# The running maximum of an mLSTM, spread over the partitions by a product of the rounded type

**Profiler page.** How to read it: one execution, slowest core, us unless ns; L and a number is a source line. 1 busy time by engine, 2 the same in 40 slices (tenths; PEclk the granted TensorE clock), 3 DMA queues, 4 the chain that set the end, 5 groups by cost and what they waited for, 6 DMA issues and landing times. The chain is left out here.

```text
span 3469.3 us, 50368 instructions
## 1 busy us (share of the span) xinstructions
PE 3298.5 (95%) x19060; PEld 2669.0 (77%) x19060; DVE 1795.9 (52%) x2674; ACT 1185.9 (34%) x1774; POOL 1098.1 (32%) x547
## 2 busy tenths in 40 slices
PE   5999999899999999997999998999999979999998
PEld 4888567788888888885677576787888847688886
DVE  2859444513368243244787555127433466677634
ACT  2233334531244122123242344324322364422223
POOL 2423001332232322322342003443444324344442
PEclk8999999999999999998999998999999989999999
DMA  6222154022221222221222340332333321233332
GB/s 181 65 56 58 43 160 140 11 62 60 62 67 55 62 63 65 61 61 44 73 72 54 102 129 22 88 97 85 91 92 92 97 60 57 71 97 91 94 94 79
DMA packets 549132, 270.16 MB, mean 78 GB/s; under 512 B 55922, under 2 KB 547146, under 8 KB 548827
## 3 DMA queue, kind: packets, MB, share of 16 engines
q1 hardware_dynamic: 547330, 267.20, 27.2%
q10 hardware_dynamic: 889, 0.30, 0.0%
q0 software_dynamic: 736, 0.17, 0.0%
HBM read 265.50 MB, written 2.10 MB: 77 GB/s over the span
## 5 line engine op out<-in xcount | busy, mean ns | idle before, releaser
L374 POOL TENSOR_TENSOR weights_low<-weight_ring,weights_high 128x1024 fp32r<-128x1024 f32 (+1 forms) x408 | 978.0, 2398 | 1800.2 <-ACT weights_high L365 1799.8
L365 ACT ACTIVATE weights_high<-weight_ring 128x1024 fp32r<-128x1024 f32 (+1 forms) x408 | 410.2, 1006 | 1246.2 <-PE ps L475 1212.8
L470 PE MATMUL ps<-u_high,weights_high 128*128 128x512 f32 (+1 forms) x1504 | 559.2, 381 | 40.9 <-DVE u_low L822 25.2
L470 PE MATMUL ps<-hidden_high,weights_high 128*128 128x512 f32 (+1 forms) x1536 | 537.6, 361 | 21.8 <-DVE hidden_low L822 16.4
L471 PE MATMUL ps<-u_low,weights_high 128*128 128x512 f32 (+1 forms) x1504 | 547.8, 374 | 0.0
L471 PE MATMUL ps<-hidden_low,weights_high 128*128 128x512 f32 (+1 forms) x1536 | 531.3, 361 | 0.0
L470 PEld LDWEIGHTS ps<-u_high,weights_high 128*128 128x128 f32 (+1 forms) x1504 | 287.3, 191 | 111.4 <-issue 32.4
L470 PEld LDWEIGHTS ps<-hidden_high,weights_high 128*128 128x128 f32 x1536 | 292.4, 190 | 77.6 <-issue 14.5
L475 PE MATMUL ps<-u_high,weights_low 128*128 128x512 f32 (+1 forms) x1504 | 336.6, 371 | 1.9 <-POOL weights_low L374 1.9
L471 PEld LDWEIGHTS ps<-u_low,weights_high 128*128 128x128 f32 (+1 forms) x1504 | 287.5, 191 | 55.4 <-issue 3.4
L471 PEld LDWEIGHTS ps<-hidden_low,weights_high 128*128 128x128 f32 x1536 | 290.8, 189 | 46.2 <-issue 0.2
(11 more groups left out here) (510 smaller groups left out, 4462.6 us busy)
## 6 DMA issues: line engine op xcount, KB each, us to landing
weight_ring<-in_w_in SPq DMA_DIRECT2D x262, 256.0 KB, 3.2
weight_ring<-in_w SPq DMA_DIRECT2D x256, 256.0 KB, 3.1
weight_ring<-in_w_mod SPq DMA_DIRECT2D x192, 256.0 KB, 3.8
weight_ring<-in_w_up SPq DMA_DIRECT2D x88, 256.0 KB, 3.1
weight_ring<-in_w_out SPq DMA_DIRECT2D x48, 256.0 KB, 3.2
weight_ring<-in_w_down SPq DMA_DIRECT2D x32, 256.0 KB, 3.1
weight_ring<-in_w_mla_out SPq DMA_DIRECT2D x32, 128.0 KB, 2.3
weight_ring<-in_w_conv_out SPq DMA_DIRECT2D x32, 128.0 KB, 2.3
```

Source lines behind the costliest of these rows:

```text
L365: act.activation(core.ring_high[:, split_slot(run, q), 0:n], core.ring[:, slot, 0:n], ACT.Copy).then_inc(core.high_ready.sem, 1)
L374: core.nc.gpsimd.tensor_tensor(core.ring_low[:, split_slot(run, q), 0:n], core.ring[:, (run.first + q) % SLOTS, 0:n], high.bitcast(F32), A ...
L470: pe.matmul(to, w_high[:, k, 0:m], high(k, a, b), start=(first and k == ks[0]), stop=False, skip_group_check=True)
```

**Timings so far.**

| what | value |
|---|---|
| time, median of 3 runs | 3470.92 us (3470.29 to 3474.7) |
| span of the profiled execution | 3469.3 us |
| TensorE (PE) busy | 3298.5 us, 95% of the span |
| VectorE (DVE) busy | 1795.9 us, 52% |
| ScalarE (ACT) busy | 1185.9 us, 34% |
| GpSimd (POOL) busy | 1098.1 us, 32% |
| L1920, matmul instructions | 40, of 640 ns each (median) |
| L1968, idle time of ScalarE ahead of it until L1920 ended | 35.9 us in 20 waits |

**Task.**

```python
def step(carry, xs):
    cmat, nvec, m = carry
...
    bcum = jnp.cumsum(lf, -1)
    log_d = jnp.where(causal, bcum[..., :, None] - bcum[..., None, :] + li[..., None, :], -jnp.inf)
    inter = bcum + m[..., None]
    m_row = jnp.maximum(inter, jnp.max(log_d, -1))
    a_inter = jnp.exp(inter - m_row)
    s = jnp.einsum('bhld,bhsd->bhls', qf, kf) * jnp.exp(log_d - m_row[..., None])
    num = a_inter[..., None] * jnp.einsum('bhld,bhde->bhle', qf, cmat) + jnp.einsum('bhls,bhse->bhle', s, vf)
    den = a_inter * jnp.einsum('bhld,bhd->bhl', qf, nvec) + jnp.sum(s, -1)
    h = num / jnp.maximum(jnp.abs(den), jnp.exp(-m_row))[..., None]
...
    m_new = jnp.maximum(b_last + m, jnp.max(w_src, -1))
    a_state = jnp.exp(b_last + m - m_new)
    w = jnp.exp(w_src - m_new[..., None])
```

**Patch.** There are now a tile of the maxima and a tile of ones in fp32r. The maxima tile lies where it lay before, through a second name for the same memory; the ones are copied once per layer by VectorE. The scan writes its result rounded, and ScalarE copies it into the maxima tile. The product L1920 then has both operands in fp32r.

```diff
--- before.py
+++ after.py
@@ -1124,7 +1124,7 @@
 
                     after(step[0] if j == 0 and d == 0 else step[0] - 3)
                     row(nc.vector.tensor_copy(mrow[rd[d], c:c + 1], mrow[rd[d], 12:13]))
-                    k = row(nc.vector.tensor_tensor_scan(back(maximum[rd[d], chunks(c)], d), back(rows[rd[d], G, chunks(c)], d),
+                    k = row(nc.vector.tensor_tensor_scan(back(maximum[rd[d], chunks(c)].bitcast(F32R), d), back(rows[rd[d], G, chunks(c)], d),
                                                          back(rows[rd[d], G, chunks(c)], d), mrow[rd[d], 12:13], ALU.max, ALU.max))
                     after(k)
                     row(nc.vector.tensor_tensor(mrow[rd[d], 12:13], maximum[rd[d], end:end + 1], rows[rd[d], B_, end:end + 1],
@@ -1812,7 +1812,7 @@
     mla, mla_out = core.free[:, F_MLA:F_MLA + 4 * T].rearrange("p (f t) -> p f t", t=T), view(core, A_MLA, 4)
     ktok = core.free[:, F_KTOK:F_KTOK + NT * 512].rearrange("p (n h e) -> p n h e", h=4, e=P)
 
-    maxima = core.free[:, 0:4 * T].rearrange("p (h t) -> p h t", t=T)
+    maxima, ones = core.maxima.rearrange("p (h t) -> p h t", t=T), core.round_ones
     pr = [core.free[:, 3072 + 512 * i:3584 + 512 * i].rearrange("p (h t) -> p h t", t=P) for i in range(2)]
     kw = [core.free[:, 4096 + 512 * i:4608 + 512 * i].rearrange("p (h e) -> p h e", e=P) for i in range(2)]
     inter = core.free[:, 5120:5636].rearrange("p (g e) -> p g e", e=258)
@@ -1902,7 +1902,7 @@
                 turn_values(n)
         pe.wait_ge(s["k_copied"].sem, s["k_copied"].at(NT))
         pe.wait_ge(s["v_copied"].sem, s["v_copied"].at(4))
-        pe.wait_ge(s["picks_ready"].sem, s["picks_ready"].at(2))
+        pe.wait_ge(s["picks_ready"].sem, s["picks_ready"].at(3))
         def score(n):
             d, c, _ = steps[n]
             k = out_no[n]
@@ -1917,7 +1917,7 @@
                       skip_group_check=True)
             if k == 0:
                 pe.wait_ge(s["maxima_ready"].sem, s["maxima_ready"].at(4))
-            pe.matmul(above, core.ones[rd[d], :], maxima[rd[d], :, chunks(c)], start=False, stop=True, skip_group_check=True)\
+            pe.matmul(above, ones[rd[d], :], maxima[rd[d], :, chunks(c)], start=False, stop=True, skip_group_check=True)\
                 .then_inc(s["scored"].sem, 1)
 
         pe.wait_ge(s["cleared"].sem, s["cleared"].at(3))
@@ -2022,6 +2022,7 @@
     def _(dve):
         for i, source in enumerate((core.ident, core.late)):
             nc.vector.tensor_copy(core.picks[:, i, :], source).then_inc(s["picks_ready"].sem, 1)
+        nc.vector.tensor_copy(ones[gates.both, :], core.ones[gates.both, :]).then_inc(s["picks_ready"].sem, 1)
         for n in range(NT):
             dve.wait_ge(s["k_turned"].sem, s["k_turned"].at(n + 1))
             nc.vector.tensor_copy(ktok[:, n].rearrange("p h e -> p (h e)"), k_banks[n % 4]).then_inc(s["k_copied"].sem, 1)
@@ -2170,7 +2171,7 @@
     def passed(self):
         s, no, ntk, n_steps = self.s, self.n_outs, self.ntk, self.n_steps
         self.copied.passed(4)
-        for name, k in (("k_turned", NT), ("k_copied", NT), ("cleared", 3), ("v_turned", 4), ("v_copied", 4), ("picks_ready", 2),
+        for name, k in (("k_turned", NT), ("k_copied", NT), ("cleared", 3), ("v_turned", 4), ("v_copied", 4), ("picks_ready", 3),
                         ("maxima_ready", 4), ("scored", no), ("decay_ready", 4 * no), ("p_ready", no), ("kw_ready", n_steps),
                         ("products", n_steps), ("attended", no), ("inter_scaled", 4 * no), ("num_ready", no),
                         ("state_ready", 4 * n_steps), ("den_step", 3 * no), ("out_added", self.n_added), ("counted", 4 * ntk),
@@ -3794,6 +3795,9 @@
                             project_stage(core, l)
                         with ExitStack() as inner:
                             core.free = space(inner, f"heads{l}", FREE)
+                            at = nc.sbuf_base - 4 * FREE
+                            core.maxima = nc.alloc_sbuf_tensor_at(f"maxima{l}", [P, 4 * T], F32R, offset=at)[:, :]
+                            core.round_ones = nc.alloc_sbuf_tensor_at(f"round_ones{l}", [P, P], F32R, offset=at + 4 * 5640)[:, :]
                             core.picks = inner.enter_context(nc.sbuf_tensor(f"triangles{l}", [P, 2, P], F32R))[:, :, :]
                             attention_stage(core, l)
                             next_block()
```

**Outcome.** The edit hardly moved the run time (-0.44%).

The changed kernel took 3456.24 us (median of 4 runs, 3454.3 to 3459.2) against 3470.64 us (4 runs); the ratio is 0.9956, 95% interval 0.9942 to 0.997, that is 10.4 to 20.1 us less. In a second measurement it took 3458.73 us (5 runs) against 3471.39 us (25 runs), 12.7 us less.

The account below looks back on a forecast made before the run. TensorE's stream was taken to bound the mLSTM steps: 20 scores x 0.82 us = 16.4 us saved, less up to 1.5 us given back and under 0.3 us for copying the ones, giving 3455.5 us, range 3451 to 3462.

Parts of the forecast that it names:

- The cause: mLSTM step that yields an output: TensorE's stream sets the 5.05 us pace, and product L1920 holds 1.05 us of it.
- The loop through the other engines: ScalarE's decays, attention products, VectorE's L2032 and next score hang on the score's end, so this loop also loses 0.82 us.
- The size of the term: Product L1920 as one rounded pass: 1.05 to 0.23 us, saving 0.82 us in each of 20 scores, 16.4 us.
- The rival: 0.76 us idle ahead of L1946 is a fixed price of changing products: only 4.6 us saved, 3466 us; chance 0.07.
- What was to be given back: Last steps, VectorE's statistics (0.84 us) ahead of the state update: up to about 0.25 us in six steps, 1.5 us.

**Why the prediction was right, and the steps that were off.**

The prediction said 3455.5 us (3451 to 3462), faster by 0.82 us in each of 20 scores. The kernel took 3456.24 us, and 3458.73 us in a second measurement. Point by point:

- **The cause.** TensorE's stream bounds a step of the mLSTM, and the product that spreads the running maximum lies in it. This held: the step fell from 5.05 to 4.42 us. With that product alone put back to f32, and the rounded scan and the new tiles kept, the kernel took 3471.18 us against 3471.39 us before the change (ratio 0.9988 to 1.0007). The rounded product is the cause: 0.63 us x 20 = 12.6 us of the 12.7 us measured beside it.
- **The loop through the other engines.** It was said to shrink by as much, as the decays, the attention products and the multiplication of the scores all start from the end of the score. This held: ScalarE's idle time ahead of the decays went from 1.03 to 0.40 us, and the distances from the load of the attention products to the multiplication of the scores and to the next score stayed within 0.01 us.
- **The size of the term, missed.** The prediction took 0.23 us as the place of the new product, from the big products of 128 rows, and so 0.82 us as the saving. It measured 0.42 us and 0.63 us. The step that failed is that the spacing of products of one tile height was carried to a product between two of another: its weights (4 rows) can't be loaded under the 128-row product before it, nor the next weights under it. The first of the two is the 0.19 us a score that were missed; the second falls into the time of the next product, before as after. The profile before showed it already: the causal mask's product ahead of it, also fp32r with 512 columns, held 0.43 us from its load to the load of the 4-row product (648.97 to 649.40, the rows below), with 0.24 us of "issue" in it, and not 0.23 us. With the product widened to 128 rows the place fell to 0.23 us and the step to 4.04 us; issued twice, the second instance cost 0.24 us.
- **The rival.** The prediction also weighed that the whole 0.76 us of idle time between the f32 product's loads and the next load was a fixed price of changing products, for a gain of 4.6 us. Of the gap 0.24 us is left, what a second instance of the product costs: the gap was the stream of the f32 product. With the load of 0.18 us taken off, the place was 0.87 us for f32 and is 0.24 us for fp32r. So the f32 product is not two of the new passes, as the prediction read it (two of 0.24 us would be 0.48 us); each of its two instructions costs about 0.44 us. The forecast did not rest on that reading; only the price of this rival did.
- **What was to be given back, missed.** Up to 1.5 us was allowed for steps in which VectorE computes statistics. Nothing came back: the eleven distances between the mask products of the first layer fell from 54.92 us (599.12 to 654.04) to 48.03 us (598.85 to 646.88, in the profile of the second measurement), 0.63 us each, late ones too. Only in the kernel with the product widened to 128 rows, with its step at 4.04 us, did one such step show 4.18 us (631.05 to 635.23). The copy of the ones took 0.20 us.

The two misses partly cancelled: the term promised 3.8 us too much (16.4 for 12.6), and the forecast stood about 1 us above the full term (3470.92 - 16.4 = 3454.5 us) for what was to be given back. The terms as stated, up to 1.5 and 0.3 us given back, allow up to 3456.3 us; the 3455.5 us is inside them, not their sum. By the numbers now known the sum is 3470.6 - 12.6 = 3458 us, near the second measurement; the first, 3456.24 us, agrees with it within its interval (10.4 to 20.1 us of gain). That the forecast lay within 0.8 us of the first measurement was luck: it is 3.2 us under the second.

The Trainium skill, "TensorE: Matmul & The Clock Gate", section "The mechanism" in Part 3, says that a load of weights overlaps running matmuls "only when row_grp differs", and also, in the same section, that a load for the background buffer is pulled ahead. The traces agree that loads are pulled ahead, and not that it takes another row group: with the product widened, its 128-row load starts at 635.31 under the 128-row product begun at 635.23, and with the product issued twice in the same 4 rows the two loads take 0.29 us together, for 0.18 us of one. Between a product of 4 rows and one of 128, which share the 4 rows, the load of 0.18 us stands free. To which buffer a load goes, no trace here shows.

The Trainium skill, "FP8 and Floating Point Precision", section "TensorE Precision Notes", has a full FP32 product make 4 passes through the array. The trace agrees roughly: 0.87 us of stream for f32 against 0.24 us for fp32r, 3.6 times.

The rows of the kernel before with the mask product (L1916), 0.43 us ahead of the 4-row product's load at 649.40:

```profile
648.97 0.19 PEld L1916 LDWEIGHTS ps<-triangles 128*128 128x128 f32 x1
...
649.40 0.29 PEld L1920 LDWEIGHTS ps<-heads,ones 4*128 4x128 f32 x2 [0.24 <-issue]
```

**What to carry to other kernels.**

Where TensorE's stream sets the time of a step, look for f32 products with few rows: a small height made this one no cheaper (1.05 us for 4 x 512 in f32; in fp32r 4 rows stream in 0.24 us, 128 rows in 0.23 us), and the rounded type took 0.63 us off each. For the price of the new product, read load to load the place of a product that also has a neighbour of another height; here a 4-row product among 128-row ones also paid for loads that are hidden elsewhere. And weigh the preparation of a widened operand with the gain: here 0.38 us a step was bought with 3.0 us at the start of the stage in the first layer and 4.2 us in the second, where VectorE's copies of the keys, and the first score behind them, had to wait for the clearing.

**What the runs showed of the hardware.**

- Where a product of 4 rows stood between products of 128 rows, the weight load was exposed on both sides: 0.18 us load plus 0.24 us stream for a 512-column fp32r product, against 0.23 us among products of 128 rows and 0.24 us for a 4-row product behind its equal. Widening the 4 rows to 128 saved 0.38 us per score (4.42 to 4.04 us).
- A 4-row product of 512 columns held 0.87 us beside its load in f32 and 0.24 us in fp32r.
- VectorE's scan of 4 x 128 took the same 464 ns with a rounded output as with f32.
- Two 128 x 128 casts on VectorE took 2.43 us with a clearing of 128 x 1536 by GpSimd started at the same time, and 1.11 us in the changed kernel, where GpSimd cleared two tiles of 128 x 516. In both the casts ended 0.15 us after GpSimd's clearing of its 128 x 516 tiles (595.46 after 595.31, 591.06 after 590.91); that they wait for GpSimd is likely and was not tested.
